# Hybrid attention block on eight cores: the release of feed-forward weight loads, from ten units back to five

### What is the reference?

```python
y = jnp.concatenate([attn_lat, gla_lat], axis=-1) @ w_out[l]
x = x + gt1 * rmsnorm(y, g_post_mix[l])
h2 = modulate(rmsnorm(x, g_pre_ffn[l]), sh2, sc2)
g, u = jnp.split(h2 @ w_ffn_in[l], 2, axis=-1)    # 1024 x 5632
f = (jax.nn.silu(g) * u) @ w_ffn_out[l]           # 2816 x 1024
x = x + gt2 * rmsnorm(f, g_post_ffn[l])
```

### What does the change do?

The wait ahead of a load is moved. Before, load n waits for the unit that held its place, n - 10. Now it waits for a unit further on: the distance is ten for loads 10 to 13, nine for 14 to 17, eight, seven and six for the next fours, and five for 30 to 32. Each load still waits for the unit whose place it takes, since that one comes earlier. Order and number of the loads stay.

```diff
@@ -730,7 +730,7 @@
             what, j, *half = unit
             n = FUNITS.index(unit)
             if n >= F_RAWS:
-                sp.wait_ge(f_used.sem, f_used.at(FUNITS[n - F_RAWS]))
+                sp.wait_ge(f_used.sem, f_used.at(FUNITS[n - F_RAWS + (n - F_RAWS) // 4]))
             elif n + 2 in LATE:
                 sp.wait_ge(*unit_done([u for u in UNITS if n + 2 in (UNIT_PLACE[u], UNIT_HIGH.get(u))][-1]))
             elif n < F_TOKENS:
```

### What does the profiler show before the change?

The page is one execution under the profiler, slowest core; times in us unless marked ns, Lnnn a source line. Parts: engine busy times, 40 slices in busy tenths (PEclk is TensorE's granted clock), DMA queues, the critical chain, the costliest instruction groups (busy, mean ns, idle before and its releaser), DMA issues.

```text
span 390.8 us, 6424 instructions; the slowest of 8 cores (372.4 to 390.8 us)
## 1 busy us (share of the span) xinstructions
PE 368.0 (94%) x2514; PEld 308.4 (79%) x2514; DVE 231.3 (59%) x356; ACT 204.6 (52%) x352; POOL 32.8 (8%) x86
## 2 busy tenths in 40 slices
PE   8687999799999999999999999897999999999994
PEld 5554897688898988898998987665888888888873
DVE  0088461334141526899864485677796689757952
ACT  2445471243563142887765415266776567656741
POOL 2000004922000000000531000000000000000000
PEclk9966999899999999999999999898988888888887
DMA  7999995975751824887102053958998899899001
GB/s 209 312 356 342 298 279 186 305 256 200 242 207 33 307 57 161 268 300 252 44 8 102 2 216 107 299 225 277 348 335 293 270 325 363 283 323 366 6 0 54
DMA packets 13625, 86.13 MB, mean 220 GB/s; under 512 B 1907, under 2 KB 2171, under 8 KB 4124
## 3 DMA queue, kind: packets, MB, share of 16 engines
q1 hardware_dynamic: 11284, 68.95, 52.6%
q10 hardware_dynamic: 2312, 16.78, 12.5%
HBM read 85.20 MB, written 0.52 MB: 219 GB/s over the span
## 4 chain that ended last, share of the span: by engine, by line
PE 82%; DMA 7%; DVE 4%; ACT 3%; issue 1%; SPq 1%; DVEq 0%; ACTq 0%
PE ps L884 23%; PE ps L1113 18%; PE ps L1140 9%; PE ps L782 5%; DMA arena<-in_x_slots 5%; PE ps L858 4%; PE ps L874 4%; PE ps L1087 2%; PE ps L934 2%; DMA arena<-in_w_gkz 2%; DVE arena_r L1509 1%; PE ps L999 1%; PE ps L927 1%; PE ps L840 1%; PE ps L972 1%
## 5 line engine op out<-in xcount | busy, mean ns | idle before, releaser
L884 PE MATMUL ps<-arena_r 128*128 128x256 f32 (+1 forms) x720 | 97.7, 293 | 2.4 <-DVE arena_r L1509 2.4
L884 PEld LDWEIGHTS ps<-arena_r 128*128 128x128 f32 x720 | 92.6, 193 | 5.6 <-issue 4.0
L1792 DVE TENSOR_TENSOR arena_r<-arena,att_r 128x2048 fp32r<-128x2048 f32 x17 | 38.8, 2285 | 2.8 <-ACT att_r L1417 2.8
L1792 DVE TENSOR_TENSOR arena_r<-arena,ada_mem_r 128x2048 fp32r<-128x2048 f32 x16 | 36.3, 2286 | 5.0 <-ACT ada_mem_r L1417 5.0
L1509 DVE TENSOR_TENSOR arena_r<-arena,arena_r 128x1024 fp32r<-128x1024 f32 (+1 forms) x22 | 26.4, 1242 | 21.6 <-ACT arena_r L1258 21.5
L1113 PE MATMUL ps<-arena_r,gla_mem_r 128*128 128x512 f32 x88 | 37.8, 430 | 0.0
L1417 ACT ACTIVATE att_r<-arena 128x2048 fp32r<-128x2048 f32 x17 | 32.2, 1910 | 3.2 <-PE ps L1140 1.9
L1417 ACT ACTIVATE ada_mem_r<-arena 128x2048 fp32r<-128x2048 f32 x16 | 30.5, 1908 | 2.0 <-PE ps L1113 1.0
L1113 PE MATMUL ps<-ada_mem_r,gla_mem_r 128*128 128x512 f32 x88 | 31.3, 441 | 0.0
L1113 PE MATMUL ps<-att_r,gla_mem_r 128*128 128x512 f32 x88 | 30.6, 432 | 0.0
L1258 ACT ACTIVATE arena_r<-arena 128x1024 fp32r<-128x1024 f32 (+1 forms) x22 | 22.4, 1067 | 14.5 <-PE ps L884 5.3
(11 more groups left out here) (241 smaller groups left out, 592.8 us busy)
## 6 DMA issues: line engine op xcount, KB each, us to landing
arena<-in_w_ffn_in SPq DMA_DIRECT2D x22, 1024.0 KB, 11.4
ada_mem<-in_w_ada ACTq DMA_DIRECT2D x16, 1024.0 KB, 7.0
arena<-in_w_ffn_out SPq DMA_DIRECT2D x11, 1024.0 KB, 9.4
arena<-in_x_slots SPq DMA_DIRECT2D x10, 512.0 KB, 5.8
arena<-in_w_gv SPq DMA_DIRECT2D x4, 1024.0 KB, 7.7
arena<-in_w_wo SPq DMA_DIRECT2D x4, 1024.0 KB, 6.2
att<-in_w_ada SPq DMA_DIRECT2D x3, 1024.0 KB, 22.7
arena<-in_w_gkz SPq DMA_DIRECT2D x2, 1152.0 KB, 6.8
```

The source lines that it names most:

```text
L884: mm = pe.matmul(ps[:, p % 2, 0:n], x[:, b, k, :], w[:, k, :], start=(m == 0), stop=(m == 3 * KT - 1))
L1792: dve.tensor_tensor(f_low[F_PLACE[unit]], f_raw[F_PLACE[unit]], f_high[F_HIGH[unit]].bitcast(F32), ALU.subtract).then_inc(f_lo.sem, 1)
```

### What were the times without the change?

| | before |
|---|---|
| time, median of 2 runs | 392.53 us (392.27 to 392.78) |
| the profiled execution: time, span of its slowest core | 392.92 us, 390.8 us |
| spans of cores 0 to 3, cores 4 to 7 | 372.4 to 380.5 us, 384.5 to 390.8 us |
| mean granted clock of TensorE, cores 0 to 3, cores 4 to 7 | 0.973 to 0.993, 0.915 to 0.935 |
| TensorE, VectorE, ScalarE busy | 94%, 59%, 52% of the span |
| DMA | 86.13 MB, mean 220 GB/s |
| chain that ended last | TensorE 82%, DMA 7% |
| feed-forward loads, issue to landing, median | 11.4 us (in), 9.4 us (out) |

### What did the forecast say?

The prediction took TensorE to bound the feed-forward stage, with transfers nearly keeping pace. The stall at unit 24 and at most a microsecond behind it go straight onto the end: 392.5 + 3 = 395.5 us, between 392.3 and 399.5.

### What happened to the run time?

The edit cost 1.6% of the run time.

The kernel takes 399.47 us with the change, against 392.77 us before; the ratio is 1.016, with a 95% interval of 1.012 to 1.021. It is slower by 6.7 us, the right way for the forecast of 395.5 us, but more than twice the 3 us of the sum, and only just inside the range. The time given for a kernel is the median of all its executions, while the ratio of 1.016 is of the fast ones alone, and for the experiments the fast ones alone (one or two of each kernel, none with twelve extra matmuls) give differences that are within 0.6 us of those of the medians.

A forecast was written before the change was run, and what follows sets the result against it.

The forecast's parts named there:

- the sum: At unit 24, second in an empty queue: 4.8 + 3.1 = 7.9 us to land, stall 2.4 us; about 3 us on the end.
- The place: Unit 24, behind unit 26 in load order, is tightest: 10.0 us from the end of unit 20 to its use.
- The landing of the second load: Unit 24, queued behind unit 26, lands in 7.9 us and is ready 12.3 us after unit 20, a 2.4 us stall.
- its alternative: At unit 24: if the three loads released together share the engines, it lands at about 10.5 us, stall 4.9 us.
- The units behind come out just in time, at most a microsecond: Units 25, 26, 27: loads spaced 3.1 us against 3.2 us of TensorE each, adding at most a microsecond.
- The last units: Units 30 to 32, at the end of the feed-forward loads, have over 3 us to spare.
- The strongest way to a much slower kernel: Transfers at 3.1 us per unit never refill the lead; several later units wait 2 us each: 402 us; slower-by-over-2% chance 0.07.

### Why was the prediction right in place and sign, and off in size?

**The main cause.** The new rule makes the load of unit 26 wait for unit 20, and the loads of units 24 and 25 stand behind it in the same queue. Three loads, 3.1 MB, are released at once when unit 20 ends, and on the slowest core they land 6.5, 10.0 and 13.9 us later. The last, unit 25, needs 4.6 us more for its two splits and a short step of VectorE behind them, 18.5 us in all, while TensorE wanted it 13.1 us after the end of unit 20 in the kernel before (345.04 to 358.18). These 5.4 us are most of the 6.5 us by which unit 25 starts later; the rest is a slow unit 24 (below). With that one load alone moved to unit 20, and all others at their old distance, the kernel took 401.3 us against 393.6. With all the new distances kept and only units 24 and 26 exchanged in the order, it took 394.7 us against 393.6. So all but about 1 us of the 6.7 us is this one bunch. And that 1 us, hardly more than the scatter, goes with the same thing on a smaller scale: on the slowest core TensorE waits 1.1 us for unit 25, now the second of two loads released behind unit 20, and 0.2 us for unit 27, which stands behind unit 28.

**The place: right.** The prediction named unit 24, held up behind unit 26, as the tight spot, with 10 us from the end of unit 20 to its use. The trace after shows the wait of TensorE exactly there, 4.4 us from 354.85 us on, and nothing earlier in the stage has moved.

**The landing of the second load: mis-sized.** The sum had 4.8 us for a load that is alone and 3.1 us for the next, 7.9 us, and so a stall of 2.4 us; its alternative, all three sharing the engines, had 10.5 us and 4.9 us. Measured on the slowest core: it lands 10.0 us after the release (9.6 us after its own issue) and the stall is 4.4 us. In size that is nearer to the alternative, but the mechanism is that of the sum: with unit 24 put first in the queue, and released just as late, it lands 6.2 us after its issue and the third load after 12.8 us. Both terms were too kind. The 4.8 us was the minimum of 33 loads, where the first of the bunch took 6.5 us; this is 1.7 of the 2.1 us that were missing. And the 3.1 us came from a full stretch at 340 GB/s, where the loads of the bunch land 3.5 and 3.9 us apart; in the wait and in unit 24 the DMA moved 272 and 295 GB/s at shares of 0.99 and 0.97.

**"The units behind come out just in time, at most a microsecond": this step failed.** By the same spacing of 3.1 us, unit 25 was to be ready as unit 24 ended. It landed at 358.8 us, 3.9 us behind unit 24, and could not have started before 363.5 us, 5.3 us later than in the kernel before. When unit 24 was put first in the queue, released just as late, TensorE waited 0.7 us for it and 4.5 us for unit 25 instead, and the time stayed at 400.6 us. With the load of unit 26 alone moved, but to unit 19 in place of 20, the kernel took 395.6 us against 392.1. The stall had to be worked out for each load of the release, and the last one sets it.

**The clock: missing from the sum.** After 4.4 idle us the twelve matmuls of unit 24 ran at a granted clock of 0.50, the 1.2 GHz level, and took 5.49 us in place of 3.15. The Trainium skill, "TensorE: Matmul & The Clock Gate", Part 1, says that an idle array falls back to 1.2 GHz and that activity releases it; the trace agrees, at a granted 0.50. With seven extra matmuls filling 3.85 us of the stretch the low clock was gone, but the time was still 400.3 us against 392.1. Of the 2.3 us, 1.1 were hidden under the third load (at the old pace unit 24 would have ended at 362.4 us, and unit 25 was ready at 363.5). So at most 1.2 us of the 6.5 are the clock's. The trace with the extra matmuls gained 1.1 us between the release and unit 25, but the timed runs do not show it, and whether the time would keep it stays open.

**The last units: nearly right.** Units 30 to 32 were given over 3 us to spare, and TensorE waits for none of them. But units 25 and 27, counted among those just in time, are the next to run short once unit 24 is out of the way: with units 24 and 26 exchanged in the order, TensorE waits 0.6 to 1.5 us for unit 25 on four cores and 0.2 to 1.5 us for unit 27 on seven.

**The strongest way to a much slower kernel** (transfers never refill the lead, several units wait, 402 us) did not come about in its form: on the slowest core TensorE waits once for a load, and behind unit 25 the stage runs at its old pace.

**The number: luck.** 399.47 us is inside the range by 0.03 us. The range was drawn around a stall of 2.4 to 4.9 us at unit 24; it holds the result although unit 25, ready 5.3 us late, was put at no more than a microsecond, and the clock at nothing.

**Open.** Why the transfers of a bunch move slower at a nearly equal share was not tried. The traces hint at the neighbour. With the one load moved alone, the second load of the bunch landed 7.4 to 7.6 us after issue on four cores (0, 2, 5, 7) and 9.4 to 10.5 us on the other four; in each pair of cores 0-1, 2-3, 4-5, 6-7 the slow one is the one whose release came later on its own time axis. "DMA: Bandwidth & Descriptors" in the Trainium skill, section Bandwidth, states that when both cores of a memory domain stream, each gets about half of it. No run here moved one core alone, so this is not shown.

### What carries over to other kernels?

In a queue that issues in order, the distance of a load is that of the furthest-waiting load ahead of it, not what its own rule says: write down the running maximum of the waits along the order of issue before a lead is shortened. Where several loads then share one release, work out the landing of the last of them, with both splits behind it, and take the landings from loads of a bunch, not the best single one. A release one unit earlier (3.2 us here) or an exchange of two entries in the order gave back 4 to 6 us, so the cliff is narrow and worth looking for by hand.

### What did the hardware show that was not expected?

Shorter idle stretches than the 4.4 us of core 5 also led to the low clock, and not always. In the kernel after, core 1 waited 2.1 us and its next unit took 4.75 us in place of 3.15; core 7 waited 3.0 us and took 4.44 in place of 2.79; core 2 waited 2.9 us and took 3.06 in place of 2.79, at a granted clock of 1.00. The waits of 1.4 us on core 5 when unit 26 alone waited for unit 19, and of 0.9 us near the end of both kernels on core 5, brought none.

The granted clock also rose beyond the 0.81 of the stage. With the twelve extra 128x256 matmuls core 1 went from 0.81 (340 to 352 us) to 1.00 (356 to 368 us). With seven of them core 7 stayed at 0.81 (356 to 369 us), so it is not simply the form of the matmul. And with unit 24 first in the queue core 3 was granted 1.00 from 360 to 364 us, where TensorE was busy for 1.4 of 4 us, and then 0.50 from 368 to 370 us. What decides between the levels was not tried.
